# Decoder trunk on eight cores: VectorE taps in alternating order, samples' rows copied earlier, and three down products between input and output projection

## What was changed

In the up-projection VectorE does tap 1 of both halves and then tap 0 of both, where it did both taps of one half and then of the other; in the three-tap convolution of the mixer it alternates likewise between channel groups 0 and 1. The residual's scaling and sum, two dependent operations, get the silu product between them, or the next pair's scaling. On TensorE down product 2 moves ahead of the output projection. Where M has no samples, product 0 also moves ahead of the 31-tap convolution, and ScalarE evicts it after the convolution's groups and before the pooling group's; the LayerNorm sums go into product 1. The sums of squares are placed anew among products 3 to 7 and there are six buffers for squares. The first buffer for the samples' rows moves into the scratch of the norms, so that their first copy waits for the operands of the mixer instead of the last input projection; LayerNorm's temporary moves by one buffer. ScalarE evicts the products in the new order and computes the root of the norm ahead of the up-projection after product 5. With samples, the first taps of the three-tap convolution are no longer delayed by one group on ScalarE.

```diff
-NUPB, NACC, NSQ = 3, 4, 4
+NUPB, NACC, NSQ = 3, 4, 6
...
-    RPS = [at(hm_lo + i * 2 * 16 * (HC + 4), 2 * 16 * (HC + 4), BF16).rearrange("p (g n) -> p g n", g=4) for i in range(2)]
+    RPS = [at(lo, 2 * 16 * (HC + 4), BF16).rearrange("p (g n) -> p g n", g=4) for lo in (tn_lo, hm_lo)]
...
         if F:
-            plan_down(F, range(2))
+            plan_down(F, range(3))
...
         if F:
-            plan_down(F, range(2, 5))
+            plan_down(F, range(3, 5))
...
         squares_of(pre0, range(KC))
-        squares_of(post1, range(2))
+        squares_of(post1, range(3))
+        sq_order.extend([None] if post1 else [])
         squares_of(post0, range(KC))
-        squares_of(pre1, range(4))
-        squares_of(post1, range(2, 4))
-        squares_of(pre1, range(4, KC))
-        squares_of(post1, range(4, KC))
+        squares_of(pre1, range(2))
+        squares_of(post1, range(3, 5))
+        squares_of(pre1, range(2, KC))
+        squares_of(post1, range(5, KC))
...
                 mod_block(*b)
+
+        def mix_conv(M):
+
...
                 if F and mo == 0:
-                    stat((*F, "post1"), 1)
+                    stat((*F, "post1"), 2)
...
                 mix_in(t, M)
+
+            early = F and not (M and "s" in segs_of(M[1]))
             if F:
                 pe.wait_ge(dve_done, ("a", *F, NPAIR - 1))
-                row("wd", 1, F, 0, NPAIR, AA, lambda k: layer_sums(M) if M and k == 18 else None)
+            if early:
+                row("wd", 1, F, 0, NPAIR, AA)
+            if M:
+                mix_conv(M)
+            if F and not early:
+                row("wd", 1, F, 0, NPAIR, AA)
+            if F:
+                row("wd", 1, F, 1, NPAIR, AA, lambda k: layer_sums(M) if M and k == 18 else None)
+                stat(post1, 0)
+                row("wd", 1, F, 2, NPAIR, AA)
+                stat(post1, 1)
             elif M:
                 layer_sums(M)
-            if F:
-                row("wd", 1, F, 1, NPAIR, AA)
-                stat(post1, 0)
             for b in ada("down", t, 0):
                 mod_block(*b)
             if M:
                 mix_out(M, F)
             if F and M:
                 def last_sums(k):
-                    if k == 12:
+                    if k == 10:
                         stat(post0, KC - 1)
-                def first_half(k):
-                    if k == 11:
-                        for c in range(4):
-                            stat(pre1, c)
-
-                def second_half(k):
-                    if k == 8:
-                        stat(post1, 2)
+                def sums_01(k):
+                    if k == 16:
+                        stat(pre1, 0)
+                        stat(pre1, 1)
+
+                def sums_25(k):
+                    if k == 5:
+                        stat(pre1, 2)
+                        stat(pre1, 3)
+                    if k == 17:
                         stat(post1, 3)
-                        for c in range(4, KC):
-                            stat(pre1, c)
-
-                row("wd", 1, F, 2, NPAIR, AA, last_sums)
+                        stat(post1, 4)
+                        stat(pre1, 4)
+                        stat(pre1, 5)
+
+                def sums_67(k):
+                    if k == 6:
+                        stat(pre1, 6)
+                        stat(pre1, 7)
+
+                row("wd", 1, F, 3, NPAIR, AA, last_sums)
                 stat_s(post0)
-                row("wd", 1, F, 3, NPAIR, AA)
-                row("wd", 1, F, 4, NPAIR, AA, first_half)
+                row("wd", 1, F, 4, NPAIR, AA, sums_01)
                 for b in ada("down", t, 1):
                     mod_block(*b)
-                row("wd", 1, F, 5, NPAIR, AA, second_half)
+                row("wd", 1, F, 5, NPAIR, AA, sums_25)
+                row("wd", 1, F, 6, NPAIR, AA, sums_67)
                 stat_s(pre1)
-                row("wd", 1, F, 6, NPAIR, AA)
-                stat(post1, 4)
                 row("wd", 1, F, 7, NPAIR, AA)
                 stat(post1, 5)
             elif F:
-                for mo in range(2, KC):
+                for mo in range(3, KC):
                     row("wd", 1, F, mo, NPAIR, AA)
                     stat(post1, mo - 1)
                 stat(post1, KC - 1)
...
+                if last:
+                    first_tap(c)
+                elif c:
                     first_tap(c - 1)
-            first_tap(2)
+            if not last:
+                first_tap(2)
             act.wait_ge(dve_done, ("cat", l, q, 4, segs[-1]))
...
                     run(VQ[:, c, o:o + n], VB[:, c, o:o + n], AF.Square).then_inc(act_done.inc(("vq", l, q, c, seg)), 1)
+            if F and "s" not in segs:
+
+                row(F, 1, 0, FF)
             for ch in range(2):
...
                     act.wait_ge(y_out[k], ("y", P[1], k))
-            if F:
+            if F and not (M and "s" not in segs_of(M[1])):
                 row(F, 1, 0, FF)
             if M:
                 warm(AF.Ln)
@@ -921,6 +949,7 @@
                 warm(AF.Ln)
             if F:
                 row(F, 1, 1, FF)
+                row(F, 1, 2, FF)
             if M:
                 act.wait_ge(act_done, ("cat", *M, 7, segs_of(M[1])[-1]))
...
                 root((*M, "post0"))
                 square_two((*M, "pre1"), 0)
+            if F:
+                row(F, 1, 3, FF)
+            if M:
                 square_two((*M, "pre1"), 2)
             if F:
-                row(F, 1, 2, FF)
-                row(F, 1, 3, FF)
+                row(F, 1, 4, FF)
             if M:
                 square_two((*M, "pre1"), 4)
                 square_two((*M, "pre1"), 6)
                 if "s" in segs_of(M[1]):
                     square_samples((*M, "pre1"), X[1])
-                if F:
-                    root((*M, "pre1"))
             if F:
-                row(F, 1, 4, FF)
                 row(F, 1, 5, FF)
             if M:
-                if not F:
-                    root((*M, "pre1"))
+                root((*M, "pre1"))
                 operand(M, 1, range(KC))
             if F:
                 row(F, 1, 6, FF)
...
+            l, q = u
+            n, s = (l, q, f"post{sub}"), q % 2
             dve.wait_ge(dve_done, ("t", n, k))
+
+            to = src if sub and l == DEPTH - 1 else X[s]
             v.tensor_tensor(out=to["full"][:, k:k + 2, 0:NPC], in0=X[s]["full"][:, k:k + 2, 0:NPC], in1=TN2[k // 2 % 2], op=ALU.add
                             ).then_inc(dve_done.inc(("x", l, q, sub, k + 1)), 1)
             dve_done.made[("x", l, q, sub, k)] = dve_done.value
+
+        def post_all(u, sub, src):
+            post_scaled(u, sub, 0, src)
+            for k in range(2, KC, 2):
+                post_scaled(u, sub, k, src)
+                post_summed(u, sub, k - 2, src)
+            post_summed(u, sub, KC - 2, src)
         def post_samples(u, sub, src):
             l, q = u
...
-            def convolved(c):
...
-                                               scalar=pcol(l, "sconv_w", kk * 3 + c), in1=dst, op0=ALU.mult, op1=ALU.add
-                                               ).then_inc(dve_done.inc(("ca", l, q, c, seg, kk)), 1)
+                for seg in segs:
+                    if kk == 1:
+                        dve.wait_ge(act_done, ("ca0", l, q, c, seg))
+                    else:
+                        dve.wait_ge(dve_done, ("ca", l, q, c, seg, 1))
+                    dst = CA[c % 2][:, 0:NPC] if seg == "p" else by4(CA[c % 2][:, NPC:NCOL])
+                    v.scalar_tensor_tensor(out=dst, in0=Z[:, kk:kk + NPC] if seg == "p" else Zs[:, :, kk:kk + 4],
+                                           scalar=pcol(l, "sconv_w", kk * 3 + c), in1=dst, op0=ALU.mult, op1=ALU.add
+                                           ).then_inc(dve_done.inc(("ca", l, q, c, seg, kk)), 1)
+
+            def times_gate(c):
                 for seg in segs:
                     g = ("bg", l, q, c, seg)
                     dve.wait_ge(pe_done, g)
...
                     gated(c)
-                    convolved(c)
+                    tap(c, 1)
+                    tap(c, 2)
+                    times_gate(c)
             else:
                 gated(0)
                 gated(1)
-                convolved(0)
+                tap(0, 1)
+                tap(1, 1)
+                tap(0, 2)
+                tap(1, 2)
+                times_gate(0)
                 gated(2)
-                convolved(1)
-                convolved(2)
+                times_gate(1)
+                tap(2, 1)
+                tap(2, 2)
+                times_gate(2)
...
-                s1, s2, t = ring.of[("ln1", l, q, seg)][:, 0:n], ring.of[("ln2", l, q, seg)][:, 0:n], TN[2][:, 0:n]
+                s1, s2, t = ring.of[("ln1", l, q, seg)][:, 0:n], ring.of[("ln2", l, q, seg)][:, 0:n], TN[3][:, 0:n]
                 dve.wait_ge(pe_done, ("ln1", l, q, seg))
...
                 U, Us = UPB[j % NUPB]
```

(67 more changed lines are left out.)

## What the kernel has to compute

```python
def layer(x, c, past_pool, past_sconv, past_cconv, past_ffn, pos0, ...):
    mod = (jax.nn.silu(c) @ w_ada + b_ada)[:, None, :]
    sh1, sc1, gt1, sh2, sc2, gt2 = jnp.split(mod, 6, axis=-1)

    h = rms_norm(x, g_mix_pre) * (1 + sc1) + sh1
    proj = h @ w_in
    u_pool, h_b, bg, cg, a_c, b_c = jnp.split(proj, list(o), axis=-1)
    y_a, new_pool = pool_mixer(u_pool, past_pool, pos0, pool_w, pool_scale)
    z_b = cg * h_b
    conv_b, new_sconv = causal_dwconv(z_b, past_sconv, sconv_w)      # 3 taps
    y_b = bg * conv_b
    glu = a_c * jax.nn.sigmoid(b_c)
    conv_c, new_cconv = causal_dwconv(glu, past_cconv, cconv_w)      # 31 taps
    y_c = jax.nn.silu(layer_norm(conv_c + cconv_b, cln_g, cln_b))
    mix = jnp.concatenate([y_a, y_b, y_c], axis=-1) @ w_out
    x = x + gt1 * rms_norm(mix, g_mix_post)

    h = rms_norm(x, g_ffn_pre) * (1 + sc2) + sh2
    up = h @ w_up
    up_c, new_ffn = causal_dwconv(up, past_ffn, ffn_conv_w)          # 3 taps
    gate, val = jnp.split(up_c, 2, axis=-1)
    ff = (jax.nn.silu(gate) * val) @ w_down
    x = x + gt2 * rms_norm(ff, g_ffn_post)
    return x, ...
```

## Baseline

| | |
|---|---|
| median of 3 runs | 3667.8 us (3665.2 to 3862.69) |
| the profiled execution: time / span | 3670.05 us / 3669.0 us |
| spans of the eight cores | 3646.5 to 3669.0 us |
| PE busy | 3040.4 us (83%) |
| PE weight load busy | 1399.1 us (38%) |
| DVE busy | 2271.4 us (62%) |
| ACT busy | 2210.2 us (60%) |
| mean granted clock of PE, by core | 0.944 to 0.948 |
| PE idle until `gated_rows` landed | 90.4 us in 16 waits |
| PE idle until `gated_rows_s` (samples) landed | 28.3 us in 5 waits |
| PE idle until a ScalarE instruction, ahead of L436 | 195.9 us in 134 waits |
| PE idle until a down weight landed | 19.1 us in 15 waits |

### Its profile

One profiled execution on the slowest core, in us unless ns is written; L12 is line 12 of the kernel. 1 busy time (PEld: TensorE's weight loads), 2 busy tenths in 40 slices (PEclk: granted clock), 3 DMA queues, 4 the chain that ended last, 5 costly groups with the idle time before them and its releaser, 6 DMA issues.

```text
span 3669.0 us, 58113 instructions; the slowest of 8 cores (3646.5 to 3669.0 us)
## 1 busy us (share of the span) xinstructions
PE 3040.4 (83%) x18451; PEld 1399.1 (38%) x18776; DVE 2271.4 (62%) x3829; ACT 2210.2 (60%) x4879; POOL 622.4 (17%) x1158
## 2 busy tenths in 40 slices
PE   4586887988888898989897798987889778897896
PEld 2233433434334343433343344433434334343343
DVE  2373572756729476675847478493874838648393
ACT  2473653746547475666666376664856649566483
POOL 1120211212112121212121021210212112021120
PEclk9798998999999999999998899998999999999898
DMA  9997997979989798969978588786878868798684
GB/s 169 159 168 131 163 166 138 163 136 165 170 139 163 137 165 146 159 117 177 157 125 170 101 132 154 124 136 114 132 131 138 136 115 126 122 142 136 113 144 98
DMA packets 225737, 520.72 MB, mean 142 GB/s; under 512 B 28960, under 2 KB 70560, under 8 KB 225312
## 3 DMA queue, kind: packets, MB, share of 16 engines
q0 software_dynamic: 166944, 447.91, 76.7%
q1 hardware_dynamic: 58496, 69.08, 7.2%
HBM read 943.58 MB, written 25.48 MB: 264 GB/s over the span
## 4 chain that ended last, share of the span: by engine, by line
PE 38%; DMA 21%; DVE 15%; ACT 13%; issue 11%; SPq 2%; DVEq 0%; ACTq 0%; POOL 0%; POOLq 0%
PE psum L436 33%; ACT arena L658 11%; DVE arena L1332 7%; DMA gated_rows<-arena 6%; DMA arena<-w_down 4%; DMA arena<-gated_rows 4%; DVE arena L1340 3%; DMA arena<-w_ada 2%; PE psum L444 2%; PE psum L547 2%; ACT L658 2%; DMA arena<-w_in_ga 2%; DMA arena<-w_up 2%; DVE arena L1016 2%; DMA arena<-xp 1%
## 5 line engine op out<-in xcount | busy, mean ns | idle before, releaser
L436 PE MATMUL psum<-arena 128*128 128x512 bf16 (+1 forms) x14385 | 2790.7, 349 | 358.4 <-ACT arena L658 195.9
L436 PEld LDWEIGHTS psum<-arena 128*128 128x128 bf16 x14680 | 1252.7, 100 | 1849.9 <-issue 582.5
L1332 DVE SCALAR_TENSOR_TENSOR arena<-arena 128x512 f32<-128x512 bf16 x1760 | 1081.7, 654 | 227.0 <-ACT arena L658 156.9
L658 ACT ACTIVATE arena<-psum 128x512 bf16<-128x512 f32 (+5 forms) x1792 | 832.0, 539 | 528.4 <-PE psum L436 356.2
L658 ACT ACTIVATE arena<-arena 128x512 f32<-128x512 f32 (+8 forms) x1753 | 838.9, 557 | 445.9 <-DVE arena L1332 170.1
L658 ACT ACTIVATE arena<-psum,arena 128x512 f32<-128x512 f32 (+2 forms) x1236 | 812.0, 690 | 458.0 <-PE psum L436 240.3
L1463 POOL DMA_DIRECT2D arena<-w_up x704 | 379.2, 540 | 1178.0 <-PE psum L436 895.0
L1016 DVE TENSOR_TENSOR arena<-arena 128x1024 f32<-128x1024 f32 x128 | 156.1, 1220 | 451.2 <-ACT arena L658 451.2
L1340 DVE TENSOR_TENSOR arena<-arena 128x512 bf16<-128x512 f32 (+1 forms) x352 | 245.4, 701 | 27.2 <-ACT arena L658 27.2
L984 DVE TENSOR_TENSOR arena<-arena 128x1024 f32<-128x1024 f32 x128 | 154.9, 1222 | 142.2 <-ACT arena L658 142.2
L547 PE MATMUL psum<-arena 128*32 128x512 bf16 (+1 forms) x1920 | 123.8, 420 | 121.8 <-DMA arena<-gated_rows 90.4
(11 more groups left out here) (69 smaller groups left out, 536.5 us busy)
## 6 DMA issues: line engine op xcount, KB each, us to landing
arena<-w_up POOLq DMA_DIRECT2D x704, 256.0 KB, 6.9
arena<-w_down POOLq DMA_DIRECT2D x128, 704.0 KB, 13.5
arena<-w_ada POOLq DMA_DIRECT2D x64, 768.0 KB, 14.4
arena<-w_out POOLq DMA_DIRECT2D x128, 256.0 KB, 5.0
arena<-gated_rows SPq DMA_DIRECT2D x144, 135.0 KB, 9.7
arena<-cconv_cw POOLq DMA_DIRECT2D x16, 768.0 KB, 10.1
arena<-w_in_gb POOLq DMA_DIRECT2D x16, 768.0 KB, 8.8
arena<-w_in_ga POOLq DMA_DIRECT2D x16, 768.0 KB, 10.4
```

What stands on the lines that cost most here:

```text
L436: ins = nc.tensor.matmul(out[:, 0:ncols(seg)], lhsT=lhs(k), rhs=rhs(k), start=(k == 0), stop=(k == nk - 1))
L658: return nc.scalar.activation(out=out, in_=in_, func=func, **kw)
L1332: v.scalar_tensor_tensor(out=dst, in0=U[:, gv, kk:kk + NPC] if seg == "p" else Us[:, gv, :, kk:kk + 4], scalar=wk, in1=dst, op0=ALU.mult, ...
```

## On the chip

New time over old: 1.0114, so slower.

The changed kernel took 3712.46 us (median of 4 runs, lowest 3707.09), the kernel before 3670.62 us; the ratio is 1.0114 with an interval of 1.0089 to 1.0139. It is slower by 1.1%.

The account below looks back on a forecast made before the run. It took the chain of waits as the bound, with VectorE pacing TensorE in part of the up-projection and the convolution waiting for rows. 40 + 38 + 5 + 10 = 93 us gave 3575 us, between 3515 and 3640.

Parts of the forecast that it names:

- product 0 fills the rows' wait: Convolution's last group waits 8.89 us for rows; product 0 (4.9 us) fills it in 11 turns: 11 x 3.5 = 38 us.
- a little: Part of the 1.4 us per turn taken off product 0's gain: product 1 needs the bank product 0 leaves late.
- 40 us for VectorE's shorter chains: Up-projection taps and residual: 165 dependent pairs x 0.18 = 30 us, residual some 11; counted 40.
- 10 us for the samples' rows: Samples' rows copied early, against 28.3 us of waits in four turns: 10 us gained.
- 5 for the clock: TensorE at the convolution: a shorter wait for rows may keep the clock up, counted as 5 us.
- The way named to the other side: Up-projection waits on w_down and ScalarE, late product 0 eviction delays LayerNorm: 3 us in 16 turns, about 3715 us; slower 0.04.

## Review

### Why the prediction was wrong

The measured outcome is 1.1% slower, 3712.46 us against 3670.62, where 3575 us was forecast. **The main cause is that down product 0 went ahead of the convolution and the LayerNorm sums, which sat in it, went into product 1.** With product 0 put back behind the convolution, the sums in it, and all else of the change left in, the kernel took 3630.28 us, 1.5% less than before (ratio 0.9848, interval 0.9759 to 0.9936). With the sums back in product 0 only in the four turns with samples it took 3682.94 and 3704.43 us. So the two moves lose about 82 us (3712.46 - 3630.28). By the traces some 44 us of it are the place of the sums in the four turns with samples, and some 38 us the move of product 0, and of the sums with it, in the other eleven (table below). The times alone, with only two of the middle kernel, don't divide it so closely.

The mechanism behind the convolution is that TensorE has two waits in a row here, one for the convolution's rows and one for the LayerNorm (sums, root and swish on three engines), and the down products between are the filler of both. Before, product 0 carried the sums behind its 18th matmul and product 1 ran beside the LayerNorm. Spent on the rows' wait, product 0 is missing behind the convolution: the sums come a product later, and only one product is left to run beside the LayerNorm. The stretch behind the convolution rose from 276 to 378 us over the run, its idle time from 52 to 106 us, and its time at the lower granted clock from 28 to 111 us; 19 us of the length is product 2's own work in four turns (4.75 us each). With product 0 behind the convolution that idle time was 23 us and the half clock 9.

The gain ahead of it also failed to come. Mean of six cores, us per turn; the third kernel has product 0 behind the convolution and the sums in it, and the rest of the change:

| | before | changed | product 0 behind |
|---|---|---|---|
| seven turns of the first half: from the start of the input projection to the end of the convolution | 54.9 | 59.4 | 59.6 |
| ... to the end of the last down product | 120.4 | 124.8 | 122.7 |
| four later turns without samples: to the end of the convolution | 45.2 | 51.7 | 46.2 |
| ... to the end of the last down product | 112.6 | 115.5 | 109.8 |
| four turns with samples: to the end of the convolution | 69.1 | 62.7 | 62.1 |
| ... to the end of the last down product | 137.5 | 140.9 | 129.2 |

With the sums alone put back in the four turns with samples, those turns took 129.8 us, 11.1 less than in the changed kernel, which is the 44 us. The 38 us are 2.1 in each of seven turns and 5.7 in each of four. In the seven turns product 0 did hide in the wait for rows (59.4 us with it, 59.6 without), but the rows landed 4 us later than before, which takes the gain away. In the four later turns there was hardly a wait left to fill. The input projection, with the mixer's taps alternating, took 38.4 us there and 33.4 before, and the convolution's idle time was 1.5 us where it was 4.1. With product 0 ahead these turns reached the convolution's end 5.5 us later, all of product 0's 4.75 us and more.

Point by point:

- *The forecast said that product 0 fills the rows' wait and leaves one product fewer, 3.5 us in each of 11 turns, 38 us.* This is the step that failed. From the start of the input projection to the last down product these turns became 4.4 us (seven) and 2.9 us (four) longer, not 3.5 us shorter. TensorE's wait for rows did fall, from 90.8 to 31.1 us on core 5, and the products after the output projection took 504 us and not 578. But the forecast took the rows' landing and what stood behind the convolution as unchanged, and one wait as good for all eleven turns. It had not asked what product 0 did where it was.
- *It called the late eviction of product 0's bank "a little".* The wait is 2.19 us in the turn shown, more than half of what was counted as the gain.
- *It left the turns with samples out of the product order.* There product 2 came ahead of the output projection, but it took the bank of product 1, and ScalarE evicts product 1 only behind the LayerNorm. Banks handed round in order make that so. In these turns there are five, as the sixth holds the samples' sums of squares: product 1, four groups of LayerNorm sums, and then product 2 on product 1's bank. TensorE stood 10.32 us and ran at half clock afterwards. With product 1 evicted ahead of the LayerNorm, the whole change took 3664 us (median of six times, 3662.88 to 3707.67), some 48 us less, and the wait was 1.20 us.
- *It counted 40 us for VectorE's shorter chains.* The size per pair was right (four taps from 3.12 to 2.73 us, where 0.36 was forecast), and in the kernel before by itself this part gave 26 to 36 us (3642.68 against a lowest time of 3669.11 and a median of 3678.8). By the lower figure two thirds of the 40 us came, and the taps' waits for ScalarE rose from 159.4 to 214.3 us on core 5, so ScalarE is close behind; in the four turns whose feed-forward has samples the up-projection gained nothing (101.3 us a turn before, 102.7 in the changed kernel, without the first product). The Trainium skill, VectorE: DVE Perf Modes, The DRAIN you can't avoid, says, from a run of copies, that a semaphore between two operations costs nothing extra. The trace differs: a dependent sum started 1.32 us after its scaling and an independent operation 1.14 us after the sum, with both 1.22 us long.
- *It counted 10 us for the samples' rows and 5 for the clock.* The waits for samples' rows fell from 28.9 to 21.4 us on core 5. The clock went the other way: 59 us less at half clock in the convolution's stretches and 24 less in the up-projection, but 83 more behind the convolution and 40 more in the input projection.
- *The way named to the other side* was the late eviction delaying the LayerNorm, with waits on the down weights, at 3715 us and little chance. That the time came out near is luck: it counted no gain at all and 3 us in each of 16 turns, while the waits on down weights rose by only 10 us (11.3 to 21.8 on core 5). The late eviction was real, but its price was never worked out from what stands behind the convolution, and it ought to have been a main case.

One reason that looked good in the traces fell: alternating the mixer's taps makes TensorE wait 2.52 us for a bank in the input projection, and that projection grew by 38 us over the run. With this part undone the projection shrank by 44 us and the convolution's stretch grew by 49, at 3718.36 us. The rows end that stretch, so the wait ahead of it cost little or nothing.

What stays open: how the 38 us of product 0's move in the eleven turns divide between the sums' place, the bank and the clock. Evicting product 0 ahead of the convolution was not tried, since its output lies over the convolution's taps and would race with it. Why the rows land 4 us later in the first half's turns was not isolated. It comes with the order of products and not with VectorE's: from their last issue to landing the rows took in these turns 14.5 us before, 14.4 with VectorE's part in the up-projection alone, 17.1 in the changed kernel and 18.0 with VectorE's orders put back. The third product's weights may share the transfers: about the landing (35 to 55 us behind the start of the input projection) 2.1 transfers of down weights were under way per turn, against 1.1 before.

### What to carry to other kernels

Work that fills one wait is taken from where it stood: before a filler moves ahead of a wait, read which later wait it covers and what rides inside it (here two sums that start a three-engine chain), and price both, for each kind of turn by itself. A mean wait over all turns hides those in which there is none. When accumulator banks are handed round in order, a group also waits for the eviction of the group one round earlier, so a reordering has to be drawn on both engines' queues: a filler whose bank is evicted behind the very chain that it should cover fills nothing. And a wait seen in the trace is worth its time only if nothing later ends the same stretch; undo it and see whether the next wait grows.

### What the runs showed of the hardware

A VectorE operation that waits for the one just ahead of it started 0.18 us later than an independent one (1.32 against 1.14 us behind an operation of 1.22 us), and alternating two chains hides it: four 128x512 taps took 2.73 us and not 3.12. After 10.32 us of idle time TensorE's granted clock was at its lower level (0.79 over the 33 us around it, 0.57 over 16 of them), and 22 matmuls took 7.75 us and not 4.91, so this idle stretch cost over a quarter more than its own length.
